# A step of a decoder trunk: the recurrent branch moved from a stage of its own into the expert stage, in three token groups

## What was changed

The recurrent stage is removed. The new generators hg_sp, hg_pe, hg_act and hg_dve do the recurrence for one token group at a time, inside the expert stage. HgPlan gives their slots, with three steps of a plan to one slot of the loop: group 0 starts with the convolution at slot -480, group 1 at -210 beside merge and queries, group 2 at -50 and it ends at slot 36. The state of a head is kept between groups, and the branch's weights are loaded once for each group and head. The decays of attention become generators of their own. FOX0 starts 160 slots after the convolution, PLAN0 places its units by the list SLOTS0, the choice of the first experts (choose, t = 0) is spread over slots -48 to -1, FOX1 starts at slot 37 and PLAN1 takes two slots per output and query step where it took three. The first added place of the ring comes into use at slot 39 and not at 0; by_dve, which lets VectorE sum every other row, starts at slot 41 and not at 20. A few buffers lie elsewhere.

```diff
--- before.py
+++ after.py
-class Link:
...
-def stage_hgrn(nc, io, keep):
...
+START = -480
+SLOTS0 = ([("C", i, 50 + 33 * i) for i in range(3)] + [("M", n, 166 + 8 * n) for n in range(3)] + [("C", 3, 190)]
+          + [("M", 3 + n, 201 + 8 * n) for n in range(5)] + [("L", 0, 243), ("L", 1, 251)] + [("M", 8 + n, 266 + 5 * n) for n in range(16)])
...
+class HgPlan:
+
+
+    def __init__(self, g, start, pair):
+        self.g, self.start, self.pair = g, start, pair
+        self.tiles = [(y, 3 * g + y, P if 3 * g + y < 8 else NS) for y in range(3)]
+        self.width, self.full = THIRDS[g][1], sum(n for _, _, n in self.tiles if n == P)
+        self.last = self.full // 64
+
+    def at(self, v):
+        t = self.start + v
+        return t if t < 0 else t // 3
+
+    def head(self, i, v):
+        return self.at(14 + self.pair * i + v)
+
+    def walk(self, i, y, v):
+        return self.head(i, 16 + 6 * y + v)
...
-START = -900
+START = -480
-FOX0, FOX1 = FoxPlan(0, START, 10, 2), FoxPlan(1, 0, 8, 2)
-PLAN0, PLAN1 = Plan(0, START + 20, 10, 8, 20, 5, 4), Plan(1, FOX1.end, 4, 3, 12, 3, 3)
+HGS = (HgPlan(0, START, 34), HgPlan(1, START + 270, 34), HgPlan(2, START + 430, 34))
+HG_END = HGS[2].head(4, 8) + 1
+FOX0, FOX1 = FoxPlan(0, START + 160, 10, 2), FoxPlan(1, HG_END, 8, 2)
+PLAN0, PLAN1 = Plan(0, START, 10, 5, 30, 4, 4), Plan(1, FOX1.end, 4, 3, 12, 2, 2)
-MORE = ((0, SAMPLE + 8), (PLAN1.end + 8, FOX2.start - 12), (FOX2.start + 2, 2000), (FOX2.start + 2, 2000), (FOX2.start + 2, 2000))
+MORE = ((HG_END + 2, SAMPLE + 8), (PLAN1.end + 8, FOX2.start - 12), (FOX2.start + 2, 2000), (FOX2.start + 2, 2000), (FOX2.start + 2, 2000))
...
-    return at % 2 == 0 and (20 <= at < FOX1.end + 4 or FOX2.start + 4 <= at < 4 * EXPERTS - 2)
+    return at % 2 == 0 and (HG_END + 4 <= at < EXPERTS - 2 or FOX2.start + 4 <= at < 4 * EXPERTS - 2)
...
+        def hg_begins(eng, plan):
+
+            if plan.g == 0:
+                eng.wait_ge(zeroed, after(1))
+                eng.wait_ge(f_consts, after(16 * 9))
+            if plan.g == 1:
+                eng.wait_ge(fo_ok, after(12))
+                eng.wait_ge(f_stored, after(16 * fox_stores(1, 0)))
+            if plan.g == 2:
+                eng.wait_ge(hg_dve_done, when("hy_ok", 8))
+                eng.wait_ge(h_stored, after(16 * 6))
+                eng.wait_ge(ss_ok, after(3))
+                eng.wait_ge(xn_ok, after(3))
...
+        def hg_sp(sp, plan):
+            g = plan.g
+
+            def load(j, part):
+
+                u, n = {"f": (1, 1), "q": (0, 0), "v": (1, 3), "g": (0, 2)}[part]
+                sp.dma_start(w_hg[u], io["w_hgrn"][rows(4 * (j % 4) + n), :]).then_inc(hw_loaded[u], 16)
...
+                if g == 2:
+                    yield plan.head(i, 13)
+                    sp.wait_ge(q_ps, after(16))
+                    sp.wait_ge(hg_dve_done, when("dss", i))
+                    sp.dma_start(s_old, io["state_hgrn"][rows(i), :, :]).then_inc(s_loaded_h, 16)
+                    yield plan.head(i, 34)
+                    sp.wait_ge(hg_dve_done, when("dss", i + 1))
+                    sp.wait_ge(hg_dve_done, when("st_ok", updates(j + 1)))
+                    sp.dma_start(io["new_hgrn_sample"][0, :, i, :, :].rearrange("b k v -> k b v"), s_new).then_inc(hout_ok, 16)
+                    sp.dma_start(io["new_hgrn_prompt"][0, 0, i, :, :], states[i]).then_inc(hout_ok, 16)
...
+        def hg_pe(pe, plan):
...
+            def scores(j, y):
+
+                nt = plan.tiles[y][2]
+                cols = slice(y * P, y * P + nt)
+                if y == 0:
+                    pe.wait_ge(hg_dve_done, when("qk_ok", NL * (j + 1)))
+                    pe.wait_ge(hg_dve_done, when("ke_ok", j + 1))
+                    pe.wait_ge(hg_dve_done, when("k_ok", j + 1))
+                    pe.wait_ge(hg_act_done, when("hv_ok", j + 1))
+                    pe.wait_ge(hg_act_done, when("f_ok", min(j + 2, 4 * g + 4)))
+                    pe.wait_ge(hg_act_done, when("hq_ok", min(j + 2, 4 * g + 4)))
+                pe.wait_ge(hg_act_done, when("turned", 3 * j + y))
+                pe.wait_ge(hg_dve_done, when("pick_ok", 3 * j + y))
+                first = 0 if nt == P else 3
+                for lv in range(first, NL + 1):
+                    x1, x2 = (qk[:, lv, cols], qk[:, lv, cols]) if lv < NL else (k[j % 2][:, cols], q[j % 2][:, cols])
+                    last = pe.matmul(h_pa[0:nt, lv * P:lv * P + nt], x1, x2, start=True, stop=True)
+                last.then_inc(hg_pe_done, 1)
+                pe.wait_ge(hg_act_done, when("ho_ok", 3 * j + max(y - 1, 0)))
+                pe.transpose(h_turn[0:nt, 0:P], ke[:, cols], ident[:, :]).then_inc(hg_pe_done, 1)
...
+            yield plan.at(0)
+            hg_begins(pe, plan)
+            j = 4 * g
+            project(j, "f")
+            yield plan.at(3)
+            project(j, "q")
+            for i in range(4):
+                j = 4 * g + i
+                yield plan.head(i, 0)
+                values(j)
+                yield plan.head(i, 3)
+                project(j, "g")
+                if i < 3:
+                    yield plan.head(i, 6)
+                    project(j + 1, "f")
+                if i:
+                    yield plan.head(i, 8)
+                    mean(j - 1)
+                if i < 3:
+                    yield plan.head(i, 9)
+                    project(j + 1, "q")
+                yield plan.head(i, 12)
+                scores(j, 0)
+                for y, t, nt in plan.tiles:
+                    yield plan.walk(i, y, 0)
+                    if nt == P:
+                        change(j, y, 0)
+                        if y < 2:
+                            scores(j, y + 1)
+                        change(j, y, 1)
+                    else:
+                        pe.wait_ge(hg_act_done, when("turned", 3 * j + y + 1))
+                        pe.wait_ge(hg_dve_done, when("vb_ok", i + 1))
+                        pe.wait_ge(hg_dve_done, when("pick_ok", 3 * j + y + 1))
+                        for hf in range(2):
+                            last = pe.matmul(h_pa[:, 512 * hf:512 * hf + 512], keT[(3 * j + y) % 2][0:NS, :], v_batch[:, 4 * hf:4 * hf + 4, :], start=True, stop=True)
+                        last.then_inc(hg_pe_done, 1)
+                    yield plan.walk(i, y, 4)
+                    outputs(j, i, y)
+            yield plan.head(4, 2)
+            mean(j)
...
+        def hg_act(act, plan):
...
+            yield plan.at(3)
+            hg_begins(act, plan)
+            j = 4 * g
+            forget(j)
+            yield plan.at(6)
+            log(j)
+            query(j)
+            for i in range(4):
+                j = 4 * g + i
+                yield plan.head(i, 1)
+                level(j, 0)
+                level(j, 1)
+                act.wait_ge(hg_dve_done, when("kd_sub", j + 1))
+                act.activation(ke, ke, ACT.Exp).then_inc(hg_act_done, 1)
+                yield plan.head(i, 3)
+                value(j, i)
+                level(j, 2)
+                level(j, 3)
+                level(j, 4)
+                level(j, 5)
+                yield plan.head(i, 6)
+                act.wait_ge(hg_dve_done, when("st_ok", updates(j)))
+                if g == 2:
+                    act.wait_ge(hg_dve_done, when("dss", i))
+                act.activation(cut["decay"], b, ACT.Exp).then_inc(hg_act_done, 1)
+                act.wait_ge(hg_dve_done, when("hy_ok", max(j - 1, 0)))
+                act.wait_ge(hg_pe_done, when("hg_z", j + 1))
+                act.activation(cut["gate"][j % 2], h_z[:, 0:n], ACT.Sigmoid).then_inc(hg_act_done, 1)
+                if i < 3:
+                    yield plan.head(i, 9)
+                    forget(j + 1)
+                if i:
+                    yield plan.head(i, 10)
+                    root(j - 1)
+                if i < 3:
+                    yield plan.head(i, 12)
+                    query(j + 1)
+                yield plan.head(i, 13)
+                keys(j, 0)
+                for y in range(3):
+                    yield plan.walk(i, y, 1)
+                    if y < 2:
+                        keys(j, y + 1)
+                    if i < 3 and y == 1:
+                        yield plan.walk(i, y, 3)
+                        log(j + 1)
+                    yield plan.walk(i, y, 5)
+                    out(j, i, y)
+                yield plan.head(i, 33)
+                act.wait_ge(hg_act_done, when("ho_ok", 3 * j + 3))
+                act.wait_ge(hg_dve_done, when("hy_ok", j))
+                act.activation(sq, branch[g][:, i, :], ACT.Square).then_inc(hg_act_done, 1)
+            yield plan.head(4, 4)
+            root(j)
...
+        def hg_dve(dve, ch, plan):
...
+            def pick(j, y):
+
+                nt = plan.tiles[y][2]
+                dve.wait_ge(hg_pe_done, when("a_ok", 3 * j + y + 1))
+                dve.wait_ge(hg_pe_done, when("ho_ps", 3 * j + max(y - 1, 0)))
```

(138 more changed lines are left out.)

922 lines of the change are left out of this document (381 added, 541 removed).

## The computation

```python
xn = rmsnorm(x); z = xn @ W_in
f = lb + (1 - lb) * sigmoid(fpre); k = 1 - f; logf = log(max(f, 1e-20))
# HGRN2, 4 heads of 128 x 128 state, chunks of 64 tokens (8 for the samples)
b = cumsum(logf)                       # in the chunk
A = (q * k * exp(b_t - b_s)), causal   # scores in the chunk
o = (q * exp(b)) @ S + A @ v
S = exp(b_last) * S + (k * exp(b_last - b)).T @ v
o = rmsnorm_head(o) * sigmoid(g)
P_b = branch_b @ W_branch[b]; m = sum_b sigmoid(G_b xn) * P_b
h = x + m @ W_out
# experts: 8 heads, top 16 of 128 x 128 product keys, for each token
hid = sum(xn2 * u[eidx]); out = sum(gelu(hid) * w * v[eidx])
y = rmsnorm(h + out)
```

## The kernel as it stood

| | before |
|---|---|
| median of 3 runs | 4291.1 us (4285.31 to 4296.32) |
| profiled execution, span | 4292.7 us |
| TensorE busy | 3536.7 us (82%) |
| VectorE busy | 2722.5 us (63%) |
| ScalarE busy | 2294.4 us (53%) |
| GpSimd busy | 1407.1 us (33%) |
| moved by DMA | 1386.28 MB, of it 1143.02 MB by the gathers |
| chain that ended last | PE 40%, DMA 25%, DVE 12%, ACT 7% |

### Profiler output for the unedited kernel

The page is one execution under the profiler, slowest core; times in us unless marked ns, Lnnn a source line. Parts: engine busy times, 40 slices in busy tenths (PEclk is TensorE's granted clock), DMA queues, the critical chain, the costliest instruction groups (busy, mean ns, idle before and its releaser), DMA issues.

```text
span 4292.7 us, 52597 instructions
## 1 busy us (share of the span) xinstructions
PE 3536.7 (82%) x18525; PEld 2674.0 (62%) x18525; DVE 2722.5 (63%) x5720; ACT 2294.4 (53%) x4226; POOL 1407.1 (33%) x1160
## 2 busy tenths in 40 slices
PE   8999999996878999795888787898978667667666
PEld 6777676765666668563555666676856555555555
DVE  4677345136899766535764798697544957757744
ACT  4232211025675565755555667456665676666665
POOL 0000000002434333434453344233433445546554
PEclk9999899998989999896788889899988576666666
DMA  2110313348999999999999999999999999999997
GB/s 94 50 36 16 108 69 99 106 121 314 377 397 385 385 395 399 420 397 395 360 368 391 383 405 412 378 402 379 419 402 398 411 416 421 421 421 421 421 418 308
DMA packets 285828, 1386.28 MB, mean 323 GB/s; under 512 B 35287, under 2 KB 92311, under 8 KB 145269
## 3 DMA queue, kind: packets, MB, share of 16 engines
q0 software_dynamic: 158720, 1143.02, 65.7%
q1 hardware_dynamic: 126845, 239.90, 15.7%
HBM read 1353.41 MB, written 29.75 MB: 322 GB/s over the span
## 4 chain that ended last, share of the span: by engine, by line
PE 40%; DMA 25%; DVE 12%; ACT 7%; issue 4%; POOL 1%; SPq 1%; ACTq 0%; DVEq 0%; POOLq 0%
DMA p_ring<-in_peer_uv,p_idx 14%; PE psum L1561 9%; PE psum L2254 9%; DMA group<-in_peer_uv,p_idx 5%; PE psum L1640 4%; DVE p_ring L2332 4%; PE psum L1565 4%; DMA t_w<-in_w_merge 2%; PE psum L1606 2%; DMA t_w<-in_w_query 2%; ACT p_ring L2298 2%; PE psum L2116 2%; PE psum L1154 1%; PE psum L2086 1%; DVE group L2332 1%
## 5 line engine op out<-in xcount | busy, mean ns | idle before, releaser
L2235 POOL DMA_INDIRECT p_ring<-in_peer_uv,p_idx x806 | 982.4, 1219 | 1359.5 <-PE psum L2254 1249.1
L2332 DVE CUSTOM_DVE_ANT_0 p_ring<-p_ring,p_xn 128x1024 f32<-128x1024 f32 x806 | 980.7, 1219 | 524.6 <-DMA p_ring<-in_peer_uv,p_idx 510.5
L2254 PE MATMUL psum<-ident,p_ring 128*128 128x128 f32 x5944 | 1007.5, 327 | 350.0 <-ACT p_ring L2298 349.2
L2254 PEld LDWEIGHTS psum<-ident,p_ring 128*128 128x128 f32 x5944 | 843.2, 170 | 546.6 <-ACT p_ring L2298 459.5
L2298 ACT ACTIVATE p_ring<-p_ring,p_act_w 128x1024 f32<-128x1024 f32 x743 | 853.7, 1149 | 24.4
L2292 ACT ACTIVATE p_gl<-p_hid 128x1 f32<-128x1 f32 x1088 | 217.4, 200 | 984.2 <-DVE p_hid L2332 981.5
L2235 POOL DMA_INDIRECT group<-in_peer_uv,p_idx x282 | 354.7, 1258 | 1009.0 <-DVE p_idx L1930 517.0
L2254 PE MATMUL psum<-ident,group 128*128 128x128 f32 x2112 | 375.1, 337 | 157.4 <-ACT group L2298 157.0
L1561 PE MATMUL psum<-group,t_w 128*128 128x384 f32 (+1 forms) x1344 | 450.4, 479 | 30.3 <-DMA t_w<-in_w_merge 30.3
L2332 DVE CUSTOM_DVE_ANT_0 group<-group,p_xn 128x1024 f32<-128x1024 f32 x282 | 343.1, 1219 | 182.8 <-DMA group<-in_peer_uv,p_idx 182.6
L2254 PEld LDWEIGHTS psum<-ident,group 128*128 128x128 f32 x2112 | 310.9, 175 | 228.4 <-ACT group L2298 205.1
(11 more groups left out here) (342 smaller groups left out, 4581.4 us busy)
## 6 DMA issues: line engine op xcount, KB each, us to landing
t_w<-in_w_merge SPq DMA_DIRECT2D x72, 768.0 KB, 8.3
t_w<-in_w_query SPq DMA_DIRECT2D x45, 576.0 KB, 8.4
group<-in_cache_kT SPq DMA_DIRECT2D x64, 256.0 KB, 11.4
group<-in_cache_v SPq DMA_DIRECT2D x64, 256.0 KB
p_ring<-in_peer_uv,p_idx POOLq DMA_INDIRECT x806, 11.9
t_w<-in_w_conv SPq DMA_DIRECT2D x24, 512.0 KB, 7.3
t_w<-in_w_outs SPq DMA_DIRECT2D x24, 512.0 KB, 7.9
t_w<-in_w_fox SPq DMA_DIRECT2D x24, 512.0 KB, 24.6
```

The source lines that it names most:

```text
L2235: pool.indirect_dma_start(row[g], None, io["peer_uv"], bass.IndirectOffsetOnAxis(ap=idx[:, u, c:c + 1], axis=0)).then_inc(row_loaded[g], 16)
L2254: last = pe.matmul(acc[u][:, k * P:(k + 1) * P], row[given[at][0]][:, D + k * P:D + (k + 1) * P], ident[:, :], start=(c == 0 and k % 4 == ...
L2332: dve.tensor_tensor_reduce(out=row[g][:, 0:D], in0=row[g][:, 0:D], in1=xn[:, u, :], scale=1.0, scalar=0.0, op0=ALU.mult, op1=ALU.add, accu ...
```

## Forecast, written ahead of the run

The prediction took TensorE as the bound before the first gather and the DMA engines after it. From 4291 us it took 115 won in the front and added 55 lost in the loop: about 4230 us, range 4140 to 4315.

## On the chip

The edit cost 4.1% of the run time.

The change makes the kernel slower: 4467.69 us median (4457.88 to 4471.51), beside 4288.2 us of before, a ratio of 1.0412 with a 95% interval of 1.0394 to 1.043. The profiled execution has a span of 4463.6 us.

The account below looks back on a forecast made before the run.

Parts of the forecast that it names:

- TensorE sets the end over most of the way to the gathers: Before the first gather of expert rows TensorE was taken as the bound, busy 355.85 of 360 us beside the recurrent branch alone.
- a worst case: Alternating chains stall in in-order queues: front gains only 50 us, loop loses 100, about 4340 us; slower overall had chance 0.17.
- the first gather moves from 960 to 845 us: Ahead of the gathers: 70 us of TensorE work leaves, 21 and 40 us of waiting vanish, interleaving takes back 15 us.
- 61 us of waiting: Ahead of the gathers: 21 us of idle TensorE between 410 and 960 us, and some 40 us in attention.
- 40 us behind waits of the attention part: Attention part: some 40 us estimated to hide where ScalarE waits for row maxima and the value projection.
- 50 us for the third group in the first slots: First 37 loop slots: shared VectorE and TensorE and one late gather buffer cost 50 us, partly covering transfers; 55 in sum.
- the denser trunk stage is free: Gather loop, second trunk stage: its denser steps only make up for the later start, as DMA is full; no cost added.

## Review

### Why the prediction was wrong

The change was forecast to win about 60 us and lost 179. The main cause lies in two places, and runs on the chip separate them. First, the recurrence of the third token group in the first 39 slots of the gather loop: the changed kernel took 248 us from the first gather to slot 39, and the kernel before with the same slot plan but no recurrence there took 132 us, so the recurrence costs 116 us. Second, that slot plan itself: put alone into the kernel before, it costs 53 us (4343.6 beside 4290.45 us), 68 us behind slot 39 less some 15 us won ahead of it. And the way to the gathers, which was to pay for both, gave nothing back: the first gather starts at 964.7 us, before it was 960.6 us. With these 4 us the sum is 173 us; the profiled spans differ by 171 us and the medians by 179 us.

**What held.** That TensorE sets the end over most of the way to the gathers (busy 640 of the last 664 us of it), and the DMA engines in the loop behind slot 39. In the first 39 slots the DMA share falls to 0.59, and that time is not made up. The forecast named a worst case, in which the front gains only 50 us and the loop loses 100 because two chains stall one another in each in-order queue. It was too small by 128 us, and its mechanism is borne out only in part. Beside the convolution, where VectorE went through 90 of its steps (56 us), TensorE waited 31.7 us for VectorE's updates of the recurrent state, and 10.2 us in the same group alone. But the runs that took the chains apart were slower, and not faster, by 22 us for the third group and by 41 us more for the other two.

**The step that failed: the first gather moves from 960 to 845 us.** The forecast took 70 us of TensorE's time for the recurrence away with the third group and let 61 us of waiting vanish, 21 us of idle TensorE and 40 us behind waits of the attention part. From 50 us to the first gather TensorE's busy time fell by 45 us (885 to 840 us), and its idle time grew by 49 us (25 to 74 us). Its share of TensorE's time was read from an inner stretch of the old recurrence (105 us of 356); of the whole (390 us busy from 30 to 438 us, without the decays of attention) it is an estimated 115 us, so that reading is not what made the gain too large. What failed is that the time was taken as an amount that goes with the tokens.

TensorE had been full because nine tiles of a head stood beside the projections of the next head. With three tiles to a pass and half of the PSUM banks, projections and tiles follow one another. When the recurrence was given slots of its own, beside nothing, a group of 384 tokens took 172 and 173 us, where its share by tokens of the old recurrence (30.0 to 456.5 us) is 151 us: an estimated 44 us more for two groups, or 52 us without the decays of attention that were made in the old stretch.

Lying beside other work hides 40 us, the difference in the first gather between that run and the one with only the third group apart (1006.1 and 966.1 us). All of it comes from merge and queries, beside which 50 us are hidden; beside the convolution 9 us are lost, as group 0's attention ends at 519.8 us in the changed kernel and at 510.7 us with nothing beside. The rest of the account is the start of the third group and the choice of the first experts, which now share the stretch ahead of slot 0. The choice now comes behind the queries: before the change 210 of 256 matmuls of the group's queries stood ahead of the first gather, now all 256 do, 87 beside 72 us of TensorE. No run took these apart. The 40 us that were to hide behind the waits of the attention part could not: in the plan group 0 ends ahead of attention and group 1 starts behind it, and ScalarE still waits 49.5 us for the row maxima there, where it was 53.0 us, and 77.5 us for the value projection, where it was 74.8 us.

When the projections of the next head got two banks of their own and went between the tiles, VectorE's wait for a head's first scores fell from 50.8 to 22.5 us in one group, and the kernel won 34 us. So banks and order together are shown to be 31 of the 44 (or 52) us, by the lengths of the two groups (160 and 154 us). That the remainder is the filling and draining of twelve short passes in place of four long ones is likely, but only argued; that the scores now have one buffer in PSUM where they had two is a rival that was not tried. The Trainium skill says in its page "Perfetto Trace Analysis", section "Matmuls", that independent groups of matmuls should rotate through different PSUM banks, so that the reading of one overlaps the next. The runs agree with it by those 34 us, in which the order of issue changed as well.

**The term that was mis-sized: 50 us for the third group in the first slots.** It is 116 us. The chain is hidden beside the gathers only in part. Issued wholly ahead of slot 0, the rest of the third group took 179 us and the slots then 93 us, 272 in sum, and mixed they took 248, so mixing saves 24 us over that run. Laid end to end, the 179 us and the 132 us of the slots without a recurrence would be 311 us, of which mixing hides 63. Of the 116 us, 31 are one fault of order. The program that issues the transfers stored a head's states, and waited for them, ahead of loading the next head's value weights; TensorE waited 41.2 us for these in three waits. With the loads taken out of that order the kernel ran in 4436.9 us, 31 us less. The Trainium skill, page "DMA: Bandwidth & Descriptors", section "Rules for kernel authors", advises to issue a transfer early and to wait for it late; the 31 us agree. The forecast had not read the order of the transfers at all.

**The step that failed outright: the denser trunk stage is free, as the DMA share is full there anyway.** The kernels with the new plan take 3206 to 3218 us from slot 39 to the last gather, the one with the old plan 3140. A mean share of 0.99 over 2280 us is no proof that a plan has slack: with the new one it is 0.98, and the rate falls from 393 to 385 GB/s. Which of the plan's changes does it stays open.

**What was thought of and is not a cause.** That the added gather place is first used at slot 39: the kernel before with that alone took 4288.25 us, a ratio of 1.0004 (0.9992 to 1.0015).

### What to carry to other kernels

A busy share belongs to an arrangement, and not to the work. Before a stage is cut into groups and laid beside others, ask what fills its engines now (here the next head's projections between nine tiles) and whether the cut keeps it, with banks to spare; one run in which the cut stage stands alone gives the price. A chain of short waits laid into the slots of a gather loop is paid for in good part by these slots (here 39 slots took 248 us where they had taken 132), and a slot plan should be timed by itself before work is moved into it, even where the mean DMA share is 0.99.

### What the runs showed of the hardware

The granted clock of TensorE was lower where the engine stood more. Where the recurrence filled the engine it was 1.00; in the changed kernel it was 0.84 as a mean over the stretch beside the convolution, where TensorE was busy 200 of 250 us, and 0.71 in the first 39 slots, busy 157 of 249 us. The two do not go strictly together: with the third group issued ahead of slot 0, it was 0.71 in one stretch and 0.59 in the next, busy 61 and 62% of them. Work that is spread thin thus also runs in part at the lower of the two levels. The value projection's matmuls, 128x128 each, took 276 ns on average at a granted clock of 1.00, 315 ns at 0.84 and 377 ns at 0.71. Some of the greater busy time of TensorE (3596.7 beside 3536.7 us, for 48 matmuls more) goes with it: the recurrence's own 2100 matmuls took 455 us where they had taken 416, summed one by one.
